# Twelve score products in pairs, four groups of steps one half slot later, one buffer held longer

**Profile.** One profiled execution on the slowest core, in us unless ns is written; L12 is line 12 of the kernel. 1 busy time (PEld: TensorE's weight loads), 2 busy tenths in 40 slices (PEclk: granted clock), 3 DMA queues, 4 the chain that ended last, 5 costly groups with the idle time before them and its releaser, 6 DMA issues.

```text
span 2378.4 us, 28485 instructions
## 1 busy us (share of the span) xinstructions
PE 2362.0 (99%) x11452; PEld 1939.2 (82%) x11452; DVE 1426.4 (60%) x1701; ACT 1183.9 (50%) x1695; POOL 241.7 (10%) x336
## 2 busy tenths in 40 slices
PE   9999999999999999999999999999999999999998
PEld 7887888888888888888887778788888888888887
DVE  6655665665566545665865565576554554557775
ACT  6544454454445444555655455465444444446554
POOL 0053004305300430000000010000000000000000
PEclk9999999999999999999999999999999999999999
DMA  6565457446545655666665454456555555655554
GB/s 211 195 173 164 142 178 190 157 154 183 167 137 182 174 169 169 222 206 194 211 216 190 142 179 149 152 179 227 186 188 195 189 184 194 193 181 193 195 194 142
DMA packets 241073, 430.79 MB, mean 181 GB/s; under 512 B 32212, under 2 KB 35933, under 8 KB 240942
## 3 DMA queue, kind: packets, MB, share of 16 engines
q1 hardware_dynamic: 227808, 413.38, 54.4%
q10 hardware_dynamic: 13134, 15.60, 2.2%
HBM read 423.66 MB, written 5.29 MB: 180 GB/s over the span
## 4 chain that ended last, share of the span: by engine, by line
PE 89%; POOL 5%; DVE 2%; DMA 1%; issue 1%; ACT 1%; ACTq 0%; SPq 0%; POOLq 0%; DVEq 0%
PE gemm L1328 27%; PE gemm L1330 27%; PE gemm L1329 27%; POOL arena L2283 5%; PE side L904 3%; DMA arena<-delta_blocks 1%; DVE arena L1751 1%; DVE weight_lo L1745 1%; PE side L1251 1%; PE side L998 0%; PE side L1266 0%; PE side L1290 0%; DMA arena<-in_x_dram 0%; PE side L1064 0%; PE side L1220 0%
## 5 line engine op out<-in xcount | busy, mean ns | idle before, releaser
L1745 DVE TENSOR_TENSOR weight_lo<-weight_raw,weight_hi 128x1024 fp32r<-128x1024 f32 x780 | 970.5, 1248 | 736.3 <-ACT weight_hi L1356 735.0
L1356 ACT ACTIVATE weight_hi<-weight_raw 128x1024 fp32r<-128x1024 f32 x780 | 821.9, 1056 | 863.2 <-PE gemm L1330 822.7
L1328 PE MATMUL gemm<-weight_hi,x_hi 128*128 128x512 f32 x2368 | 943.8, 399 | 1.1 <-DVE weight_lo L1745 1.1
L1330 PE MATMUL gemm<-weight_hi,x_lo 128*128 128x512 f32 x2368 | 924.6, 390 | 0.0
L1329 PE MATMUL gemm<-weight_lo,x_hi 128*128 128x512 f32 x2368 | 924.0, 390 | 0.0
L1328 PEld LDWEIGHTS gemm<-weight_hi,x_hi 128*128 128x128 f32 x2368 | 445.4, 188 | 100.2 <-issue 9.7
L1330 PEld LDWEIGHTS gemm<-weight_hi,x_lo 128*128 128x128 f32 x2368 | 445.2, 188 | 94.3
L1329 PEld LDWEIGHTS gemm<-weight_lo,x_hi 128*128 128x128 f32 x2368 | 445.9, 188 | 88.9 <-issue 1.4
L1328 PE MATMUL gemm<-weight_hi,lhs_hi 128*128 128x512 f32 x736 | 287.4, 390 | 0.0
L1330 PE MATMUL gemm<-weight_hi,lhs_lo 128*128 128x512 f32 x736 | 286.8, 390 | 0.0
L1329 PE MATMUL gemm<-weight_lo,lhs_hi 128*128 128x512 f32 x736 | 286.7, 390 | 0.0
(11 more groups left out here) (186 smaller groups left out, 1024.0 us busy)
## 6 DMA issues: line engine op xcount, KB each, us to landing
weight_raw<-in_w_in_dram SPq DMA_DIRECT2D x207, 1024.0 KB, 5.1
weight_raw<-in_w_out_dram SPq DMA_DIRECT2D x48, 1024.0 KB, 5.1
weight_raw<-in_w_gate_dram SPq DMA_DIRECT2D x44, 1024.0 KB, 5.2
weight_raw<-in_w_up_dram SPq DMA_DIRECT2D x44, 1024.0 KB, 5.1
weight_raw<-in_w_down_dram SPq DMA_DIRECT2D x44, 1024.0 KB, 5.0
arena<-rel_line ACTq DMA_DIRECT2D x8, 384.0 KB, 5.3
arena<-delta_blocks ACTq DMA_DIRECT2D x16, 128.0 KB, 5.2
arena<-in_x_dram ACTq DMA_DIRECT2D x4, 512.0 KB, 6.0
```

The lines of the kernel that those rows point to most:

```text
L1328: e.matmul(pair[i][:, :], xh[:, s], wh, start=first, stop=False)
L1330: m = e.matmul(pair[i][:, :], xl[:, s], wh, start=False, stop=last)
L1356: return e.activation(o, i, ACT.Copy, scale=scale)
L1745: return e.tensor_tensor(o, x, y, op)
```

**Timings so far.**

- time, median of three runs: 2379.36 us
- the profiled execution: its time, its span: 2380.18 us, 2378.4 us
- TensorE matmuls: busy: 2362.0 us, 99% of the span
- VectorE, ScalarE, GpSimd: busy: 1426.4, 1183.9, 241.7 us
- mean granted clock of TensorE: 0.998 of full speed
- mean of a product's matmul; from its start to the next one's: 0.39 us; 0.23 us

**Task.**

```python
proj = jnp.matmul(u, w_in)                          # 17,000 columns, cut into jobs of 512
dq, dk_ = _l2norm(_heads(dq)), _l2norm(_heads(dk_))  # dnorm: squares, summed over the head's width
kk = jnp.einsum('cbhtd,cbhsd->cbhts', kc, kc)        # dsc 0, 1, 4
a_mat = jnp.where(strict, bc[..., :, None] * kk * decay_mat, 0.0)
lhs = a_mat + jnp.eye(CHUNK)
sol = lax.linalg.triangular_solve(lhs, rhs, ...)     # nout, nin, dinv, tout, tin: inverse in 32x32 blocks
qk = jnp.einsum('cbhtd,cbhsd->cbhts', qc, kc) * decay_mat   # dsc 2, 3, 5
...
h_a = _rmsnorm(h_a) * ml_norm_w * sigmoid(ml_o) * silu(ml_z)  # mnum, msq, mgated, mout
...
gla_out = (rmsnorm(o) * gla_norm_w) * silu(gr)       # gsq, ggated, gout
mixed = jnp.concatenate([attn_out, gla_out], -1) @ w_out_2
```

**Modification.** Four steps move in the table, and block N is kept until the inverse's results are on their way to memory. The squares of the delta keys and queries (`dnorm`, with its transposes) move one half slot on, and so do the odd mLSTM outputs (`mnum` to `mout`) and the transposes of the second gated output (`gout`). The six score products of a group (`dsc`) move from six half slots to three, two in each; the order stays.

```diff
-            put(END[key] + 7, "dnorm", key, 0), put(END[key] + 7, "dnorm", key, 1)
+            put(END[key] + 8, "dnorm", key, 0), put(END[key] + 8, "dnorm", key, 1)
...
         for z, q in enumerate((0, 1, 4, 2, 3, 5)):
-            put(s + 8 + z, "dsc", g, q)
+            put(s + 8 + z // 2, "dsc", g, q)
...
-        s = END[f"mz{pr}"] + 2 if pr % 2 else END[f"dz{pr}"] + 45
+        s = END[f"mz{pr}"] + 3 if pr % 2 else END[f"dz{pr}"] + 45
         put(s, "mnum", pr), put(s + 1, "msq", pr), put(s + 2, "mgated", pr)
         put(s + 3, "mout", pr, 0), put(s + 3, "mout", pr, 2)
...
-    put(t + 1 + hp, "ggated", hp), put(t + 2 + hp, "gout", hp, 0), put(t + 2 + hp, "gout", hp, 2)
+    put(t + 1 + hp, "ggated", hp), put(t + 2 + 2 * hp, "gout", hp, 0), put(t + 2 + 2 * hp, "gout", hp, 2)
...
-        live(("N", g), ("nin", g), ("pool:dinv", g))
+        live(("N", g), ("nin", g), ("dma:tout", g))
```

**Predicted.** TensorE, its matmuls busy for 99% of the span, was taken to set the time. Stalls removed, switches spared and new stalls summed as -3.2 - 1.7 + 1.0 = -3.9 us, giving 2375.5 us, range 2372.8 to 2379.4 us.

**Outcome.** Run time went up by 0.73%.

| | before | after |
|---|---|---|
| time, median of runs | 2378.90 us (4 runs, 2378.09 to 2380.82) | 2396.43 us (4 runs, 2395.72 to 2397.24) |
| ratio after / before | | 1.0073, 95% interval 1.0055 to 1.0090 |
| the profiled execution: time, span | 2380.18 us, 2378.4 us | 2397.24 us, 2395.4 us |

A forecast was written before the change was run, and what follows sets the result against it.

The forecast's parts named there:

- four stalls of TensorE: Waits before transposes reading VectorE outputs, at 441.79, 508.21, 861.85 and 1558.21 us; 3.2 us together, nearly all to be removed.
- the paired score products: Score products two per half slot: three switches spared in each of four groups, about 0.14 us each, 1.7 us gained.
- new small stalls: About 1 us lost: two VectorE evictions just before a split, gated output closer to its reader, blocks handed out anew.
- A half slot is 2.7 us, longer than any of them, so the moves should remove nearly all.: Claim that moving steps by a half slot covers the TensorE stalls before transposes of VectorE outputs, 3.2 us together.
- The norm's transposes and the second gated output: TensorE stalls at 508.21 us (third key group) and 1558.21 us, 0.94 and 0.69 us, claimed to go with the moves.
- The two waits for the low part: TensorE's waits for the weights' low part, 1.1 us, claimed not to be touched directly by the change.
- The way to a slower kernel: Paired evictions behind GpSimd's masks delay splits, new block homes delay a claim; some 2 us a group, about 2383 us.

**Why the prediction was wrong.**

The prediction was 2375.5 us, 3.9 us faster: 3.2 us for four stalls of TensorE that should go, 1.7 us for the paired score products, less 1.0 us for new small stalls. Measured were 2396.43 us, 17 us above the top of its range.

**The step that failed: "A half slot is 2.7 us, longer than any of them, so the moves should remove nearly all."** "Them" are four stalls of TensorE before transposes of VectorE's output, 0.33 to 1.26 us each; two of them stand before the odd mLSTM outputs. The step counted how long the transposes waited before the change, not what would stand ahead of their inputs in the new place. For the odd mLSTM outputs the half slot carried ScalarE's squares from just ahead of the load of the delta rule's inverse to just behind it, and VectorE's gating to behind a weight split that waits on the same ScalarE queue. That load waits until GpSimd's inverse is done and its results are out in memory. So TensorE, which had sat idle for 0.17 and 1.10 us before these transposes, sat idle for 8.81 and 9.26 us. This is the main cause. With this move alone the kernel took 2396.28 us against 2379.53; the whole change without it took 2380.25; and with everything in the changed half slots but the load put behind the gating it took 2378.83 against 2380.55.

Nor was the stall a fixed amount that a half slot could cover. In the kernel before, too, it ended with GpSimd's inverse, whose last copy stands right ahead of GpSimd's step for the mLSTM outputs:

```profile
437.11 0.65 POOL L2342 COPY arena<-arena 128x256 f32<-128x256 f32 x1
437.62 1.01 POOL L2283 TENSOR_TENSOR stats<-stats,minus_half 128x4 f32<-128x4 f32 x1
```

So a later inverse gives a longer stall. With the load out of the way, the outputs in the later half slots still left 1.01 and 0.65 us idle; with the same pairs and the outputs in their old half slots it was 2.35 and 2.35 us.

The Trainium skill says in "Perfetto Trace Analysis", under "Tensor Engine Instruction (MATMUL, LD_WEIGHTS)", that the execution FIFO of ScalarE, VectorE and GpSimd is strict. Here the wait is that of a DMA issue in ScalarE's instruction stream, and the trace agrees with strict order there too: nothing listed behind the issue ran ahead of it, and ScalarE sat idle for 12.07 us ahead of the squares.

**The account, from the traces.** Both kernels pass the same pieces of TensorE's work; five of them, from the chain that ended last, mark off stretches. Before (first fence) and after (second), start us, us, what:

```profile
370.87 0.96 PE side L985 x2
478.51 0.89 PE side L1064 x8
...
790.01 0.96 PE side L985 x2
897.70 0.89 PE side L1064 x8
...
1537.48 6.36 PE side L1251 x40
```
```profile
369.50 0.96 PE side L985 x2
487.43 0.89 PE side L1064 x8
...
797.16 0.96 PE side L985 x2
915.54 0.89 PE side L1064 x8
...
1555.32 6.36 PE side L1251 x40
```

After minus before is -1.37 us at the first row, +8.92 at the second, +7.15 at the third, +17.84 at the fourth, +17.84 at the fifth and +17.0 at the end. So the two stretches with the odd mLSTM outputs lost 10.29 and 10.69 us, 20.98 together, and everything else gained 4.0 us (1.37 + 1.77 + 0.84). The two waits, 18.07 us idle and, with 0.16 us hidden in each, 18.4, had cost 1.6 us before, so they make 16.8 us of the 20.98. Behind them, at the granted clock of 0.50, TensorE's work up to the first product at full pace (455.45 and 885.38 us) took 3.8 and 5.6 us; the same pieces took 2.1 and 3.0 us behind a wait of 2.35 us, with only the pairs changed, that the full clock followed. The half clock so cost about 4.3 us, an estimate from these rows. Together that is 21.1 us; less about 0.5 us for the spared switches (below) it comes within 0.4 us of the 20.98.

**The norm's transposes and the second gated output: right.** Of the four stalls that were forecast to go, these two went, priced at 0.94 and 0.69 us. In the trace the stretch with the norm's transposes of the third group (478.51 to 554.79 us before, 487.43 to 562.68 after) is 1.03 us shorter, and the one with the gated output, from the fifth row to the end, 0.84 us.

**The two waits for the low part: wrong to leave out.** The prediction had TensorE's two waits for the weights' low part untouched. They went too, 0.76 and 0.33 us idle. Before, the block of the inverse's input was handed on as soon as GpSimd had done its work, to the mLSTM's decay matrix, and VectorE, which writes there, waited for the inverse's last copy, twice (total us, times, longest us):

```profile
DVE arena L1745 <- POOL arena L2342: 8.8, 2, 4.6
```

Holding the block longer gives the decay matrix another one, and the row is gone from the kernel after. It stands, with 10.8 and 9.2 us, in the two runs without the longer hold (the pairs alone, the odd mLSTM outputs alone), where TensorE still waited for the low part, and in none of the runs with it, where TensorE did not. The longer hold was not run alone; that it was the decay matrix that had the block is argued from the table of blocks.

**The pairing of the scores: the wrong sign.** A switch from products to side work and back, spared, was priced at 0.14 us from another product, 1.7 us for twelve. In the third group of the kernel after, where only the pairing and a vanished wait differ, the gain from 562.68 to 673.86 us is 0.74 us, of which the wait is 0.33 + 0.16; that leaves about 0.25 us for three switches, some 1 us for all (an estimate). But the prediction did not see that pairing leaves GpSimd's inverse less of TensorE's work to hide under. GpSimd's start of the second inverse, before (first fence) and after (second):

```profile
400.41 2.40 POOL L2283 TENSOR_TENSOR arena<-arena 128x1024 f32<-128x1024 f32 x1 [3.27 <-DMA arena<-delta_blocks]
```
```profile
401.41 2.68 POOL L2283 TENSOR_TENSOR arena<-arena 128x1024 f32<-128x1024 f32 x1 [11.18 <-DMA arena<-delta_blocks]
```

TensorE was 1.37 us ahead of before, GpSimd 1.0 us behind: 2.4 us lost to the inverse. The rows say where. The load of the inverse's blocks is issued behind a high part of the weights on ScalarE, and that waits for a product. Before (first fence), the last two of the six score products came only behind that product; after (second), all six are done when the load is issued:

```profile
393.47 1.02 PE L998 MATMUL side<-arena 128*128 128x256 f32 x4
397.11 1.05 PE L1002 MATMUL side<-arena 128*128 128x128 f32 x8
```
```profile
387.43 1.05 PE L1002 MATMUL side<-arena 128*128 128x128 f32 x8
```

The issue began at 393.76 us before and at 394.10 after, 1.7 us later against TensorE's work, about what two score products take; the transfer itself took 5.93 us instead of 5.23, the other 0.7. With the pairs alone the kernel took 2387.78 us against 2379.53. The two stretches with the odd mLSTM outputs, whose waits were 2.34 and 2.35 us instead of 0.17 and 1.10, lost 4.7 us, and the two with the waits for the low part, which grew to 1.6 us each, 2.9 us. With the whole change but the odd mLSTM outputs in their old half slots, the former two lost 3.25 us and the rest of the kernel gained 3.95 us.

**The way to a slower kernel: not the one that came.** The prediction named paired evictions on VectorE that delay the splits, and new homes of blocks that make a write wait, 2383 us together. Neither shows at TensorE in the trace after: from 60 to 2300 us it waits only at the two places above, and no product waits for a low part. So the 1.0 us set against new small stalls had nothing to pay for, either.

**What to carry to other kernels.**

Before a step is moved by a slot, look on every engine that it touches for what it passes: a DMA issue that waits long in an engine's own instruction stream is a gate, and a step moved from ahead of it to behind it pays the whole wait, on that engine and on each engine that waits for something behind it. Idle time of an engine that is not the bottleneck, such as ScalarE's 6 us at that load, costs nothing only as long as nothing urgent is put behind it. And a stall that is small because a slow side engine just finishes in time gives no room: taking work out of the bottleneck's queue ahead of it makes the stall longer.

**What the runs showed of the hardware.**

A wait of the same length is not always followed by the half clock. With the score products paired and nothing else changed, TensorE sat idle for 2.34 us at 443 us and for 2.35 us at 867 us; the stretches behind them (us, PE busy and count, granted clock, DMA share, GB/s):

```profile
446.00:451.00 5.00, 5.00 (x22) 0.73 0.74 223
...
870.00:875.00 5.00, 5.00 (x27) 1.00 0.77 227
```

The first was followed by half clock, with products 0.42 us apart until 448.6 us, the second by none. In the change with the odd mLSTM outputs put back, both waits of 2.35 us were followed by the full granted clock, 1.00.

At the level of 1.2 GHz the Trainium skill, in "TensorE: Matmul & The Clock Gate", section "Wait — 56ns, not 53.3ns?", gives 426.7 ns from start to start of back-to-back 512-column matmuls, and here it was 0.42 to 0.43 us. For 2.4 GHz it gives 215.7 ns, and here products started about 0.227 us apart; the measured number decides.
